# A hybrid decoder layer on one core: ten of eleven down-projection pairs as block products, and a new order of the last three

**Profile.** How to read it: one execution, slowest core, us unless ns; L and a number is a source line. 1 busy time by engine, 2 the same in 40 slices (tenths; PEclk the granted TensorE clock), 3 DMA queues, 4 the chain that set the end, 5 groups by cost and what they waited for, 6 DMA issues and landing times.

```text
span 662.7 us, 10171 instructions
## 1 busy us (share of the span) xinstructions
PE 652.5 (98%) x4029; PEld 582.1 (88%) x4029; DVE 535.2 (81%) x746; ACT 343.6 (52%) x547; POOL 91.8 (14%) x131
## 2 busy tenths in 40 slices
PE   8999999999999999999999999999999999999996
PEld 6878888888888889888998999999999998888885
DVE  5766999998988768345986988989989879987845
ACT  5656433443349578234653555554555565644532
POOL 4800230000405378002100000000000000000000
PEclk9999999999999999999999999999999999999999
DMA  8443042343521300262342323334234235444513
GB/s 277 129 159 100 29 128 65 96 158 96 190 65 64 121 7 19 110 191 64 98 157 63 105 87 128 93 101 128 77 115 128 68 108 207 158 148 153 164 45 127
DMA packets 50946, 75.01 MB, mean 113 GB/s; under 512 B 5329, under 2 KB 40145, under 8 KB 50642
## 3 DMA queue, kind: packets, MB, share of 16 engines
q1 hardware_dynamic: 47040, 62.26, 29.6%
q0 software_dynamic: 3568, 11.55, 4.7%
q10 hardware_dynamic: 290, 0.55, 0.2%
HBM read 69.60 MB, written 6.84 MB: 115 GB/s over the span
## 4 chain that ended last, share of the span: by engine, by line
PE 94%; DVE 2%; ACT 1%; issue 1%; DMA 1%; POOL 0%; DVEq 0%; POOLq 0%; SPq 0%; ACTq 0%
PE PS L1626 38%; PE PS L1966 27%; PE PS L2004 12%; PE PS L2015 4%; PE PS L1845 2%; PE PS L1700 2%; PE PS L1676 1%; PE PS L1675 1%; PE PS L1856 1%; PE PS L1779 1%; PE PS L1670 1%; DMA A<-in_x_dram 1%; PE PS L1741 1%; PE PS L1710 1%; ACT A L905 1%
## 5 line engine op out<-in xcount | busy, mean ns | idle before, releaser
L1626 PE MATMUL PS<-hT_lo,w_hi 128*128 128x512 f32 (+2 forms) x280 | 102.0, 364 | 0.0
L1626 PE MATMUL PS<-hT_hi,w_hi 128*128 128x512 f32 (+2 forms) x280 | 100.7, 360 | 0.0
L1626 PE MATMUL PS<-hT_hi,w_lo 128*128 128x512 f32 (+2 forms) x280 | 100.7, 359 | 0.0
L1085 DVE TENSOR_TENSOR w_lo<-raw,w_hi 128x2048 fp32r<-128x2048 f32 x21 | 48.1, 2291 | 19.0 <-ACT w_hi L726 18.8
L1966 PE MATMUL PS<-hT_hi,W_r 128*128 128x256 f32 x216 | 61.1, 283 | 0.0
L1966 PE MATMUL PS<-hT_hi,s_w 128*128 128x256 f32 x216 | 61.1, 283 | 0.0
L1966 PE MATMUL PS<-hT_lo,s_w 128*128 128x256 f32 x216 | 61.1, 283 | 0.0
L1626 PEld LDWEIGHTS PS<-hT_hi,w_hi 128*128 128x128 f32 (+1 forms) x280 | 52.5, 188 | 8.4
L1626 PEld LDWEIGHTS PS<-hT_lo,w_hi 128*128 128x128 f32 (+1 forms) x280 | 52.6, 188 | 7.3 <-issue 0.2
L1626 PEld LDWEIGHTS PS<-hT_hi,w_lo 128*128 128x128 f32 (+1 forms) x280 | 52.6, 188 | 7.2
L1966 PE MATMUL PS<-s_t,s_w 128*128 128x256 f32 x288 | 57.8, 283 | 0.6 <-ACT PS L954 0.6
(11 more groups left out here) (306 smaller groups left out, 1685.9 us busy)
## 6 DMA issues: line engine op xcount, KB each, us to landing
raw<-in_w_in_dram SPq DMA_DIRECT2D x15, 1024.0 KB, 5.5
W_f<-in_w_gate_dram SPq DMA_DIRECT2D x9, 1024.0 KB, 5.3
W_f<-in_w_up_dram SPq DMA_DIRECT2D x9, 1024.0 KB, 5.3
W_f<-in_w_down_dram SPq DMA_DIRECT2D x16, 512.0 KB, 3.5
raw<-in_w_o_dram SPq DMA_DIRECT2D x4, 1024.0 KB, 4.9
W_f<-in_w_down_dram SPq DMA_DIRECT2D x3, 1024.0 KB, 4.9
A<-in_x_dram SPq DMA_DIRECT2D x4, 512.0 KB, 6.0
A<-in_x_dram POOLq DMA_DIRECT2D x4, 512.0 KB, 5.6
```

The source lines that it names most:

```text
L1085: dve.tensor_tensor(lo, raw_view(j), hi.bitcast(F32), ALU.subtract).then_inc(s_lo, 1)
L1626: o = pe.matmul(out, lhs[a], rhs[b], start=(first and n == 0), stop=(last and n == 2))
```

**Timings so far.**

| what | value |
|---|---|
| median of 3 runs | 664.41 us (664.1 to 664.52) |
| the profiled execution | 664.47 us, span 662.7 us |
| granted TensorE clock, mean | 0.999 of full |
| TensorE busy (matmuls) | 652.5 us, 98% |
| VectorE busy | 535.2 us, 81% |
| ScalarE busy | 343.6 us, 52% |
| 545 to 591 us (first sweep): TensorE / VectorE busy | 45.92 / 42.04 us of 46 |
| 602 to 636 us (second sweep): TensorE / VectorE busy | 34.00 / 26.11 us of 34 |

**Task.**

```python
h = rmsnorm(x, norm_pre_ffn[l])
ff = jax.nn.silu(jnp.einsum('bsd,df->bsf', h, w_gate[l])) * jnp.einsum('bsd,df->bsf', h, w_up[l])
ff = jnp.einsum('bsf,fd->bsd', ff, w_down[l])      # 512 x 2816 by 2816 x 1024
x = x + rmsnorm(ff, norm_post_ffn[l])
```

**Modification.** Ten pairs instead of eight are taken in two sweeps (`NB = 10`), so one classical pair is left, between the sweeps. The row sums of pairs 8 and 9 are formed inside the first sweep, after the low columns of steps 4 and 6. The last three steps are interleaved: product 4 of the first two of them, product 2 for row block 0 of both, then the last pair's product 4, which closes the first halves of row blocks 2 and 3 (their second halves, banks 5 and 7, are final after the join); then row blocks 0 and 1 close by halves. The squares, gains and stores follow that order.

```diff
@@ -98,11 +98,14 @@
     S_BANKS = ((4, 5, 6), (1, 2, 3))
     Y_A_AT = {23 + 2 * h: h for h in range(HEADS_A)}
     TURN_BANK = (4, 6, 4, 2)
-    NB = 8
+    NB = 10
     STEPS = [("one", c) for c in range(NB)] + [("all", NB)] + [("two", c) for c in range(NB)]
     STEPS += [("all", c) for c in range(NB + 1, FT // 2)]
     ND = len(STEPS)
     MID = NB
+    LAST = (2, 3, 0, 1)
+    HALVES = [(2, 1), (3, 1), (2, 0), (3, 0), (0, 0), (0, 1), (1, 0), (1, 1)]
+    OPENING = (0, 1, 4, 6)
 
     with ExitStack() as ctx:
         def sb(name, shape, dt=F32):
@@ -212,7 +215,7 @@
         T_RAW = {1: a1(20480, 1024), 2: a1(21504, 1024), 3: a1(2048, 1024), 4: A2[:, 6912:7936]}
         RING = (0, 1, 4)
         SUMS = (3, 2)
-        fin = hT_f[:, 0:4 * D].rearrange("p (s n) -> p s n", s=2)
+        squares, fin = hT_f[:, 0:4 * D], hT_f[:, 4 * D:8 * D].rearrange("p (t n) -> p t n", t=TB)
         first_sum, third_sum = hT_f[:, 6144:7168], hT_f[:, 7168:8192]
         junk = a1(18432, 1024)
         junk_mid = a1(10240, 1024)
@@ -370,7 +373,7 @@
         NORMS = [("in", t) for t in range(TB)] + [("hgrn", 0)]
         for t in range(TB):
             NORMS += [("mix", t), ("ffn", t)]
-        NORMS += [("out", t) for t in range(TB)]
+        NORMS += [("out", t) for t in LAST]
 
         def norm(kind, t):
             return NORMS.index((kind, t)) + 1
@@ -488,6 +491,9 @@
                 eng.wait_ge(s_acc, 4)
             else:
                 eng.wait_ge(s_step, n - (n > NB))
+
+        def squared(i):
+            return i + 1 + sum(n < i for n in OPENING)
 
         def sums_before(d):
             return sum(STEPS[e][0] != "all" for e in range(d + 1))
@@ -596,10 +602,10 @@
                     sp.dma_start(step_raw(d)[:, 0:D], y).then_inc(s_dw[d % 4], 16)
                 else:
                     sp.dma_start(view(step_raw(d), J_DN + c), raw_src(J_DN + c)).then_inc(s_dw[d % 4], 16)
-            for t in range(TB):
+            for i, t in enumerate(LAST):
                 for half in range(2):
                     c = slice(half * 512, (half + 1) * 512)
-                    sp.wait_ge(s_fin, 2 * t + half + 1)
+                    sp.wait_ge(s_fin, 2 * i + half + 1)
                     sp.dma_start(out_d[t * P:(t + 1) * P, c], x2[:, t, c]).then_inc(s_out, 16)
             sp.wait_ge(s_out, 16 * 2 * TB)
 
@@ -713,7 +719,7 @@
             pool.wait_ge(s_x2s, 16)
             steps_done(pool, NB)
             pool.dma_start(A2[:, 0:TB * D], x2_d).then_inc(s_x2r, 16)
-            for t in range(TB):
+            for t in LAST:
                 pool.wait_ge(s_ss, norm("out", t))
                 inv_of(12 + t)
 
@@ -1040,7 +1046,24 @@
             columns_of_step_hi(1)
             pass_on(NS - 1, 2)
             rows_of_step_hi(1)
+            def square_half(i):
+                t, half = HALVES[i]
+                b = 2 * t + half
+                act.activation(squares[:, b * 512:(b + 1) * 512], PS[:, b, :], ACT.Square,
+                               accum_out=ss[:, 32 + b:33 + b]).then_inc(s_sqh, 1)
+                act.wait_ge(s_sqh, squared(i))
+                if i in OPENING:
+                    act.activation(ms[:, 32 + t:33 + t], ss[:, 32 + b:33 + b], ACT.Copy, scale=1.0 / D,
+                                   bias=EPS).then_inc(s_sqh, 1)
+                else:
+                    act.activation(ms[:, 12 + t:13 + t], ss[:, 32 + b:33 + b], ACT.Identity, scale=1.0 / D,
+                                   bias=ms[:, 32 + t:33 + t]).then_inc(s_ss, 1)
+
             for d in range(2, ND):
+                if d == ND - 1:
+                    steps_done(act, MID + 1)
+                    square_half(0)
+                    square_half(1)
                 if d <= MID:
                     rows_of_step_hi(d)
                     columns_of_step_hi(d)
@@ -1054,20 +1077,9 @@
                     for t in range(2):
                         act.wait_ge(s_join, 3 + t)
                         act.activation(third_sum[:, 512 * t:512 * (t + 1)], PS[:, 4 + 2 * t, :], ACT.Copy).then_inc(s_u, 1)
-            for t in range(TB - 1):
-                act.wait_ge(s_dn, t + 1)
-                mean_square(fin[:, t % 2, 0:D], PS[:, 2 * t:2 * t + 2, :].rearrange("p a n -> p (a n)"), 12 + t)
-            t = TB - 1
-            for half in range(2):
-                act.wait_ge(s_dn, t + half + 1)
-                act.activation(fin[:, t % 2, half * 512:(half + 1) * 512], PS[:, 2 * t + half, :], ACT.Square,
-                               accum_out=ss[:, 32 + half:33 + half]).then_inc(s_sqh, 1)
-                act.wait_ge(s_sqh, 2 * half + 1)
-                if half == 0:
-                    act.activation(ms[:, 32:33], ss[:, 32:33], ACT.Copy, scale=1.0 / D, bias=EPS).then_inc(s_sqh, 1)
-                else:
-                    act.activation(ms[:, 12 + t:13 + t], ss[:, 33:34], ACT.Identity, scale=1.0 / D,
-                                   bias=ms[:, 32:33]).then_inc(s_ss, 1)
+            for i in range(2, len(HALVES)):
+                act.wait_ge(s_dn, i - 1)
+                square_half(i)
 
 
         @block.vector
@@ -1485,7 +1497,7 @@
             def ff_row_sums(c):
                 if c == 0:
                     dve.wait_ge(s_x2s, 16)
-                dve.wait_ge(s_fr, 2 * c + 2)
+                dve.wait_ge(s_fr, FT if c >= 8 else 2 * c + 2)
                 p = pair_raw(c)
                 own = pieces(row_sums_of(A2, c))
                 link(dve.tensor_tensor(own, p[:, 0:2][:, ::-1], p[:, 1:4:2][:, ::-1], ALU.subtract))
@@ -1575,7 +1587,7 @@
                     take(n - 1)
                 if n + 1 < NS:
                     columns_lo(n + 1, 1)
-                if n % 2 == 0 and n // 2 < NB:
+                if n % 2 == 0 and n // 2 < 8:
                     ff_row_sums(n // 2)
                 if n + 2 == NS:
                     step_sums(0)
@@ -1590,6 +1602,8 @@
                 if d + 1 < MID:
                     step_sums(d + 1)
                 columns_of_step_lo(d)
+                if d in (4, 6):
+                    ff_row_sums(6 + d // 2)
             rows_of_step_lo(MID)
             columns_of_step_lo(MID)
             step_sums(MID + 1)
@@ -1601,17 +1615,15 @@
                 rows_of_step_lo(d)
             dve.wait_ge(s_x2r, 16)
             dve.wait_ge(s_go, 16)
-            for t in range(TB):
-                o = fin[:, t % 2, D:2 * D]
-                if t < TB - 1:
-                    dve.wait_ge(s_ss, norm("out", t))
-                    link(dve.tensor_tensor(o, PS[:, 2 * t:2 * t + 2, :].rearrange("p a n -> p (a n)"), gain_out,
-                                           ALU.mult))
-                else:
-                    for half in range(2):
-                        c = slice(half * 512, (half + 1) * 512)
-                        dve.wait_ge(s_sqh, 2 * half + 1)
-                        link(dve.tensor_tensor(o[:, c], PS[:, 2 * t + half, :], gain_out[:, c], ALU.mult))
+            dve.wait_ge(s_join, 8)
+            dve.wait_ge(s_dsum, sums_before(ND - 1))
+            for i, (t, half) in enumerate(HALVES):
+                o = fin[:, t, :]
+                c = slice(half * 512, (half + 1) * 512)
+                dve.wait_ge(s_sqh, squared(i))
+                link(dve.tensor_tensor(o[:, c], PS[:, 2 * t + half, :], gain_out[:, c], ALU.mult))
+                if i in OPENING:
+                    continue
                 dve.wait_ge(s_rs, norm("out", t))
                 for half in range(2):
                     c = slice(half * 512, (half + 1) * 512)
@@ -2047,23 +2059,23 @@
                     pe.wait_ge(wait, n + t + 1)
                     o = step_rows(MID, t, (0, 1), (half,))
             o.then_inc(s_step, 1)
-            for d in range(MID + 1, MID + 1 + NB):
+            for d in range(MID + 1, ND - 3):
                 step_ready(d)
                 for i in (2, 4, 3):
                     o = step_product(d, i)
                 o.then_inc(s_step, 1)
-
-            step_ready(ND - 2)
-            for t in range(2):
-                step_rows(ND - 2, t)
+            for d in (ND - 3, ND - 2):
+                step_ready(d)
+                step_product(d, 4)
+            for d in (ND - 3, ND - 2):
+                step_product(d, 2, tiles=(0,))
             step_ready(ND - 1)
             for t in range(2):
-                step_rows(ND - 1, t).then_inc(s_dn, 1)
-            step_rows(ND - 2, 2)
-            step_rows(ND - 1, 2).then_inc(s_dn, 1)
-            for half in range(2):
-                for d in (ND - 2, ND - 1):
-                    o = step_rows(d, TB - 1, (0, 1), (half,))
+                step_product(ND - 1, 4, tiles=(t,)).then_inc(s_dn, 1)
+            step_product(ND - 1, 2, tiles=(0,)).then_inc(s_dn, 1)
+            for i, t in ((3, 0), (2, 1), (3, 1)):
+                for d in range(ND - 3, ND):
+                    o = step_product(d, i, tiles=(t,))
                 o.then_inc(s_dn, 1)
 
     return nc
```

**Outcome.** Run time stayed within half a per cent, up by 0.22%.

The changed kernel takes 665.35 us (median of 21 runs, 664.59 to 667.62), the kernel before 664.39 us in the same session (median of 21, 663.92 to 665.14). The ratio is 1.0022, 95% interval 1.0015 to 1.0030: slower by about 1 us. The times of the changed kernel lie in two groups, 13 from 664.59 to 665.55 us and 8 from 666.74 to 667.62 us. The median lies in the lower group, whose own median is 665.19 us, and the profiled execution (664.93 us) is of that group.

The account below looks back on a forecast made before the run. The prediction took TensorE to bound the down projection, with VectorE's keeping up deciding the outcome. Its terms, -2.7 + 1.5 + 2.2 + 0.4 = +1.4 us, gave 665.8 us, range 664.2 to 667.2.

Parts of the forecast that it names:

- Twelve matmuls fewer: Down projection on TensorE: two pairs go from 48 classical matmuls to 42, so 12 matmuls and 2.72 us leave.
- The first sweep has no room on VectorE: First sweep: two new row sums, 2.1 us together, against 0.4 us slack; about 1.5 us of TensorE stalls.
- The new ending wants the last but one pair after six matmuls of the pair before it: Second sweep's ending: low parts wait behind the last pair's sums, ready some 3.6 us in; a stall of about 2.2 us.
- VectorE's closing work costs 0.4 us more: Tail: six multiplies and four pairs of final sums crowd into the last 8 us of matmuls; 0.4 us added.

**Why the prediction was right.**

The forecast was slower by 1.4 us, 665.8 us within 664.2 to 667.2; measured were 0.96 us and 665.35 us. It had four terms.

*Twelve matmuls fewer give 2.72 us.* Right: the beat is 0.227 us before and after. That the gain is real, and is only taken back, is shown by the run that left out both the two new row sums and the last pair's block sums on VectorE: 662.81 us, 1.4 us under the 664.22 us of the kernel before in that session, with 0.78 us of waits still in its trace.

*The first sweep has no room on VectorE; two new row sums of about 1.05 us cost TensorE 1.5 us.* Right. A step takes VectorE 5.34 us without idle time and TensorE 5.44 us. One row sum took 1.06 us, and TensorE lost 0.64 and 0.77 us, 1.41 us in all. With the two sums alone left out the kernel took 663.91 us, 1.44 us less, and both waits were gone. The Trainium skill, "VectorE: DVE Perf Modes", section "The TRN2 errata", gives (N + 151) / 0.96 ns for an fp32 add of two tensors; the trace agrees, with 0.69 us at 512 and 2.29 us at 2048 elements, for sums and differences alike.

*The new ending wants the last but one pair after six matmuls of the pair before it, while its low parts stand in VectorE's queue behind the sums of the last pair, whose weights land just then: 2.2 us.* Right in place and size: the weights landed at 642.5 us, the low parts were done at 646.09, and TensorE lost 2.14 us. With the last pair's block sums alone left out the kernel took 664.22 us, 1.13 us less; 1.14 us of waits were left, 0.74 us of them because the larger load in the sums' stead landed later. The forecast named the order of the queue. The run that put the low parts first, with all work kept, shows that the order only chooses the victim: 2.43 us were then lost before the last pair and the time was 666.05 us or more. What costs is that, once the last weights have landed, 6.1 us of sums and splits follow on VectorE (642.52 to 648.62), while the interleaved ending gives TensorE only 6 matmuls from there to the last but one pair and 18, or 4.1 us, to the last; with the three pairs one after another it would be 18 and 36. That an earlier load or that plain order would do better was not tested.

*VectorE's closing work costs 0.4 us more.* This is the term that was mis-sized: from the last weight load to the last final sums it grew from 2.38 to 2.54 us, 0.16 us. VectorE has no idle time to speak of from 651.7 us to the end, yet its last pair of final sums starts only 0.26 us after GpSimd has the inverse root that the pair needs (659.06 to 659.32); before, it was 0.10 us (658.73 to 658.83). A crowded engine cost little here because it had almost caught up when its last input came.

With the measured terms, -2.72 + 1.41 + 2.14 + 0.16 = +1.0 us; in the traces, from the low parts of the weights just ahead of the first new row sum to the last pair of final sums, it is 1.06 us (91.88 to 92.94). The main cause of the slower time is therefore these waits of TensorE on VectorE, 3.55 us, against a gain of 2.72 us.

What the forecast did not have is the upper group of times, 8 of 21 near 667 us. In the kernel with the low parts first, an idle time of 2.5 us between weight loads was followed by half the clock, at a cost of about 1.6 us. That the same happens in the changed kernel, where three profiles give 2.1 to 2.3 us, is likely but not shown: all three are of the lower group and have the full clock there. The mean granted clock was 0.995 to 0.997 in all eight runs near 667 us and 0.998 or 0.999 in nine of the other 13. The kernel with both pieces of VectorE work left out had no time over 663.92 us.

**What to carry to other kernels.**

Before matmuls are saved by sums on another engine, count that engine's period in the stage where the sums must go: 5.34 us of work against a 5.44 us step has room for 0.1 us, not for 1.06 us. When an ending is reordered so that blocks close early, look at what the reordering asks for early: the matmul work between the landing of the last weights and their first use is what hides their sums and splits, and it shrinks with every matmul moved behind that use.

**What the runs showed of the hardware.**

In the kernel that put the low parts ahead of the last sums, TensorE had run without a wait since the first sweep, then paused for 0.4 us, did 12 matmuls, and waited again, with 2.5 us between weight loads. At the end of that wait, at 650.0 us, its granted clock fell from full to half, and it came back after about 3.4 us (0.51, 0.50, 0.50, 0.78, then 1.00 by microsecond). Two of the five runs of that kernel were about 1.4 us faster, at a mean clock of 0.999 against 0.996, so the fall seems not to come in every run. The Trainium skill, "TensorE: Matmul & The Clock Gate", section "What's actually happening", gives two states of this clock, 1.2 and 2.4 GHz; the trace agrees, with granted clocks of 0.50 and 1.00 and beats of 0.43 and 0.227 us. In three profiles of the changed kernel, 2.1 to 2.3 us between weight loads, one pair earlier, were followed by the full clock.
